# Making the bonus product at the step that reads it, in a hybrid decoder kernel on eight cores

**Profile.** The page is one execution under the profiler, slowest core; times in us unless marked ns, Lnnn a source line. Parts: engine busy times, 40 slices in busy tenths (PEclk is TensorE's granted clock), DMA queues, the critical chain, the costliest instruction groups (busy, mean ns, idle before and its releaser), DMA issues.

```text
span 2085.2 us, 63288 instructions; the slowest of 8 cores (2072.0 to 2085.2 us)
## 1 busy us (share of the span) xinstructions
PE 1802.1 (86%) x22938; PEld 1061.3 (51%) x22938; DVE 1356.4 (65%) x2685; ACT 1228.1 (59%) x2567; POOL 418.5 (20%) x530
## 2 busy tenths in 40 slices
PE   4788888888988899899988888888888889989997
PEld 2345665456555644444444555554655565444444
DVE  1567666665767557777556666577566775677666
ACT  3566776666576646642456665756666764656223
POOL 0023233332333300000002322323133330000000
PEclk9899999899999999999989999989998999999999
DMA  8220001101002363431560100110100225335116
GB/s 198 61 42 2 18 3 42 28 2 34 22 20 40 77 204 108 132 76 24 159 179 16 22 3 3 33 52 3 34 23 17 38 55 193 112 86 149 28 39 227
DMA packets 66737, 135.66 MB, mean 65 GB/s; under 512 B 9728, under 2 KB 21376, under 8 KB 62848
## 3 DMA queue, kind: packets, MB, share of 16 engines
q1 hardware_dynamic: 60384, 94.47, 13.7%
q0 software_dynamic: 6048, 37.15, 9.9%
HBM read 126.69 MB, written 42.04 MB: 81 GB/s over the span
## 4 chain that ended last, share of the span: by engine, by line
PE 60%; ACT 13%; DVE 12%; issue 10%; DMA 1%; SPq 1%; DVEq 0%; POOL 0%; ACTq 0%; POOLq 0%
PE p L1224 37%; PE py L1246 3%; DVE hT L1830 3%; ACT L1526 3%; PE p L1318 2%; PE p L1483 2%; PE p L1329 2%; PE p L1455 1%; ACT work L1552 1%; PE p L1303 1%; PE p L1280 1%; PE p L1246 1%; ACT work L1542 1%; PE p L1337 1%; PE px L1372 1%
## 5 line engine op out<-in xcount | busy, mean ns | idle before, releaser
L1224 PE MATMUL p<-hT,ws 128*128 128x512 bf16 (+2 forms) x4176 | 817.4, 350 | 54.5 <-DVE hT L1830 26.0
L1224 PEld LDWEIGHTS p<-hT,ws 128*128 128x128 bf16 x4176 | 376.6, 101 | 407.1 <-issue 112.6
L1526 ACT ACT_TABLE_LOAD x195 | 250.2, 1283 | 4.7 <-PEq L2364 1.1
L2239 POOL TENSOR_TENSOR Hp<-Hsum,eend 128x128 f32<-128x128 f32 x128 | 64.8, 506 | 531.4 <-DVE Hsum L1961 531.3
L1563 ACT ACTIVATE work<-work 128x512 bf16<-128x512 f32 (+1 forms) x200 | 106.4, 560 | 108.3 <-DVE work L1839 34.7
L1638 ACT CAST work<-p 128x512 bf16<-128x512 f32 (+1 forms) x168 | 96.5, 577 | 89.1 <-PE p L1318 86.7
L1224 PE MATMUL p<-yTa,ws 128*128 128x512 bf16 (+1 forms) x640 | 144.9, 349 | 0.2
L1224 PE MATMUL p<-yTb,ws 128*128 128x512 bf16 (+1 forms) x640 | 144.6, 349 | 0.0
L1790 DVE SCALAR_TENSOR_TENSOR work<-p,der,work 128x512 f32<-128x512 f32 (+1 forms) x130 | 86.7, 667 | 81.2 <-ACT work L1542 79.1
L1839 DVE TENSOR_TENSOR work<-work,p 128x512 f32<-128x512 f32 (+1 forms) x160 | 93.2, 604 | 66.8 <-PE p L1224 60.5
L1542 ACT ACTIVATE work<-p,prm 128x512 f32<-128x512 f32 (+1 forms) x130 | 81.6, 628 | 89.5 <-PE p L1224 72.8
(11 more groups left out here) (206 smaller groups left out, 3558.3 us busy)
## 6 DMA issues: line engine op xcount, KB each, us to landing
xd<-work SPq DMA_DIRECT2D x96, 256.0 KB, 2.5
work<-xd SPq DMA_DIRECT2D x96, 256.0 KB, 5.6
work<-xT SPq DMA_DIRECT2D x64, 256.0 KB, 6.2
ws<-w_even POOLq DMA_DIRECT2D x14, 1024.0 KB, 8.0
ws<-w_odd POOLq DMA_DIRECT2D x14, 1024.0 KB, 7.8
yT<-work SPq DMA_DIRECT2D x32, 256.0 KB, 2.2
ws<-w_even POOLq DMA_DIRECT2D x8, 768.0 KB, 7.9
Hs<-swkv SPq DMA_DIRECT2D x8, 512.0 KB, 3.6
```

What stands on the lines that cost most here:

```text
L1224: ins = mm(M.ps[ps[0]][:, cols], lhsT=M.WS[slot[0]][:, w0 + k * 128:w0 + (k + 1) * 128], rhs=src(k, sl), start=k == 0, stop=k == 7)
L1526: e.add_instruction(mybir.InstLoadActFuncSet(name=M.nc.get_next_instruction_name(), engine=mybir.EngineType.Activation, act_func_set_id=fu ...
L2239: tt(out=M.Hp[:, 2 * pg:2 * pg + 2, :], in0=M.Hsum, in1=en, op=ALU.mult).then_inc(*B.on("pool_c", ("Hp",) + key))
```

**Timings so far.**

- time, median of 3 (lowest to highest): 2081.41 us (2076.22 to 2083.4)
- the profiled execution's own time: 2086.59 us
- its span on the slowest core (fastest core): 2085.2 us (2072.0 us)
- TensorE matmuls busy: 1802.1 us (86%)
- VectorE busy: 1356.4 us (65%)
- ScalarE busy: 1228.1 us (59%)
- GpSimd busy: 418.5 us (20%)
- filler matmuls (line 1246): 132.7 us, 1828 of them
- TensorE in the chain that ended last: 60% of the span
- mean granted clock of that core: 0.950

**Task.**

```python
rh, kh, vh, ah = heads(r), heads(k), heads(v), heads(a)
y, new_wkv = wkv7_scan(rh, heads(decay), kh, vh, kk, ah, wkv_state)
...
y = y.reshape(Bsz, T, B_WIDTH) * gn_g.astype(jnp.float32) + gn_b.astype(jnp.float32)
bonus = jnp.sum((rh * kh * r_k).astype(jnp.float32), axis=-1, keepdims=True) * vh.astype(jnp.float32)
y = (y + bonus.reshape(Bsz, T, B_WIDTH)).astype(h.dtype)
y_b = y * jax.nn.silu(b_z)
```

**Modification.** The steps themselves are as before. The bank for the bonus product is taken, and the product jb laid, after j2 and after the waits for the shift of v and for the epilogue of the item before; until now both came right behind j1. The wait for a free bank moves along with them. b1 is given free by jb, and so later. No priority and no estimated duration is changed.

```diff
@@ gen_joins
         b = P.turn("b1")
         yield mark(P, P.step("j1", P.since, b=b, **kw))
-        yield from until(P, lambda: P.banks(1))
-        t["bon"] = P.bank()
-        yield P.step("jb", P.since, ps=t["bon"], b=b, **kw)
         yield from until(P, lambda: P.did("p5", *d) and P.did("wopen", L), lambda: n < 1 or P.did("matrices", L, n - 1, q),
                          lambda: it["prev"] is None or P.did("chain", L, it["prev"]))
         yield mark(P, P.step("j2", P.since, **kw))
-        yield from until(P, lambda: P.did("vx_", *d), lambda: it["prev"] is None or P.did("epi", L, it["prev"]))
+        yield from until(P, lambda: P.banks(1) and P.did("vx_", *d), lambda: it["prev"] is None or P.did("epi", L, it["prev"]))
+        t["bon"] = P.bank()
+        yield P.step("jb", P.since, ps=t["bon"], b=b, **kw)
         st = mark(P, P.step("j3", P.since, **kw))
         P.leave(t["bon"])
```

**After the run.** The edit cost 0.91% of the run time.

The kernel became slower: 2103.27 us in the median of 20 executions against 2083.4 us for the kernel before in the same comparison, a ratio of 1.0091 (95% interval 1.0073 to 1.0109), 19 us. The forecast was 2070 us with a range of 2048 to 2095 us.

What follows compares the result with a forecast made beforehand. TensorE's program order was taken as the limit in the even layers. From 2081 us, 17 us gained by the freed bank and 6 us lost at the joins gave 2070 us, range 2048 to 2095 us.

Steps and rivals of the forecast that it cites:

- TensorE's program order is the limit in the even layers: Even layers, 400 to 700 us: TensorE busy 259.05 of 300.00 us, VectorE 204.44, about 41 us idle on TensorE.
- A bank stood tied up for 34 of 48 us, and the change frees it: Two joins shown: one of six ring banks held some 25 and 9 us; after the change about 1 to 2 us.
- A tenth of the idle time and of the fillers comes back, 17 us after halving: Even layers: a tenth of idle time over about 1,450 us and of 130 us filler, 33 us, halved for even odds.
- the 130 us of the sum: Filler matmuls on TensorE over the kernel, 132.7 us in the table, of which a tenth, 13 us, was to be recovered.
- The product between the shift and the join costs 6 us: Forty joins at an estimated 0.6 us make 24 us if all on the path; a quarter taken, 6 us.
- The way to the other side: Less urgent convolution work takes the free bank; three in four of forty joins 1 us later, 2095 us; slower: 0.31.

**Why the prediction was wrong.**

The main cause of the 19 us is that the kernel's planner is greedy: it decides step by step, on estimated times, and one step laid elsewhere makes it lay everything behind in another order. The order that it found after the change is 14.7 us longer by its own estimate than the one before (2276.5 against 2261.7). What shows that the loss comes by way of the order, and not from the product's new place as such: with the change in a single join of forty the kernel took 2106.61 us, 1.0% more than before, as much as with all forty; with no change but the planner's estimate of the product, 0.39 instead of 0.30 us, it took 0.8% more; and with the old order kept and only the forty products moved to their new place it took 2078.6 us, 0.2% less. A bank that is free for longer does nothing in a fixed order. In another order, found by nudging the estimates by up to 0.1%, the same change took 0.2% more than the kernel before, where the old text under those nudges took 0.6% more.

Point by point:

- *TensorE's program order is the limit in the even layers.* This held. It is also why a new order is dear: one matmul whose input comes late stops all that is laid behind it. In the kernel with one changed join there is such a wait of 8.01 us. In the changed kernel there is one of 7.9 us in the first even layer, for the samples' state, whose load of 512 KB took 9.1 us instead of 3.8, with a load of weights now issued 3 us ahead of it.
- *A bank stood tied up for 34 of 48 us, and the change frees it.* The mechanism held: a bank was held for the bonus 104 instead of 327 us in sum. The size was wrong, as two joins were taken for forty. On average a bank was held for 8.2 us, in sum 327 us out of about 1,530 us of even layers with six banks each, 3.6%; the 34 of 48 us would have been 12%. In the planner's own count, 70 of the 1,786 claims of a bank in the kernel before took the last one that was free, so there was little to gain from a further one.
- *A tenth of the idle time and of the fillers comes back, 17 us after halving.* This is the step that failed, and with it the sign: instead of 17 us back, the kernel lost 19. The sum took for granted that a freed resource can only leave the plan as it is or shorten it. A greedy plan has no such property. The fillers rose from 2674 to 2807 matmuls instead of falling (the 130 us of the sum left out those into the ring's banks, 66.9 us more), and TensorE's matmuls were busy 1808.5 us instead of 1802.1. In the first even layer on the slowest core, 16 us longer, TensorE was busy 9.4 us more and idle 6.6 us more. Whether the bank's freeing was worth anything cannot be said: the kernel with the product late but the bank held took 2134.03 us, 1.5% more than the changed one, but its order is another, too.
- *The product between the shift and the join costs 6 us.* In the old order it costs nothing that can be measured. Moved alone there, the products made VectorE wait 15.9 us in 8 joins, and the time fell by 0.2%.
- *The way to the other side was that the join finds no bank, or queues behind projections, at 2095 us.* The side was right, but not the cause. The time is above even that. In the changed kernel VectorE waits 5.9 us for the product in all, and in the planner's own count fewer claims took the last free bank, 56 instead of 70. The loss is not spread over the joins either: the first even layer took 17.9 us more (743.2 to 761.1 us, median of the cores), and the second, with the same joins, 2.3 us less.

The granted clock has a part in it that the prediction left out. In the first even layer it was 0.93 on the slowest core after the change and 0.94 before; one hundredth of 768 us is some 8 us, an estimate of its part there. The case with one changed join shows it better: after the 8.01 us wait the clock was 0.74 to 0.82 for 60 us, where the kernel before had 0.91 to 1.00 in the same three stretches, and over 340 us it was 0.88 to 0.92 on the eight cores instead of 0.94 or 0.95. That the wait brought the lower clock is a reading of these rows and was not tested by itself; the kernel before also had 0.74 in the stretch from 1360 to 1380 us, with TensorE busy for 16.59 of 20 us. The Trainium skill, on the page "TensorE: Matmul & The Clock Gate", section "Part 1: The HAM clock gate (the "warmup" mystery)", says that the clock follows how busy the array has been recently, and that idleness brings the lower of its two levels, 1.2 instead of 2.4 GHz. The row with 0.74 after a stretch with 11.39 of 20 us busy agrees.

What stays open is how much of the 19 us is the luck of one draw, and how much belongs to the changed text because it gets worse orders on average. In three pairs of the kernel with and without the change under equal estimates it cost 0.9%, 0.6% and minus 0.4%, and the last pair was picked for its good plan. The planner's own ends over 200 pairs say 8.6 us on average with nudges of 1% and 12.7 with nudges of 0.1%, more than half of its 14.7. They are a rough guide (the planner put 5.9 us of its loss into the second even layer, where minus 2.3 us was measured), and the averages change with the estimate of the product, down to minus 9.3 us. Three pairs can't confirm or refute them. Why such plans would be worse on average was not found.

**What to carry to other kernels.**

- Where a program lays out the order of the work by greedy rules, a small edit is first of all a new draw of the order. Price it by what the order does, and keep a spread of the size that a meaningless nudge gives (here 0.6 to 0.8%), whatever the edit's own merit.
- To learn what the edit itself is worth, make it in the finished order (here minus 0.2%), and set beside it a control that changes nothing but the order. If the control moves the time as much, then a single measurement of the edit with its new order says little about the edit. What is worth doing then is to search for an order again with the edit in, and to compare several orders of both.
- A resource's time in use is to be summed over all its uses before it is priced; the two that a timeline happens to show may be the extremes (22.7 us where the mean is 8.2).

**What the runs showed of the hardware that was not expected.**

- A bad order can come with a lower granted clock over hundreds of microseconds. With the product late and its bank held, the clock was 0.89 to 0.91 on all eight cores from 1360 to 1700 us (before 0.94 or 0.95), and the second even layer took 818.5 instead of 789.4 us, though the planner had put it only 2.4 us longer than before.
- Eight cores agree on where a given order is slow: the second even layer took between 806.9 and 817.1 us on them in the kernel with one changed join, and between 783.4 and 791.6 us before. Such a loss of 20 us belongs to the program, not to a single core.
- The same transfer can take twice as long in another order of the work. The load of the samples' state, 512 KB, took 6.1 to 9.1 us on the eight cores when 1 MB of weights was issued just ahead of it, and 3.5 to 3.9 us when the weights were issued after it. That the one load slows the other was not tested by itself.
